# T2 and the late weight pieces reordered ahead of the own keys, attention one pair earlier

## The diff under test

T2's sums are made on VectorE before the own key weights, its high part is cast on ScalarE before the second row square and the own keys, and the casts and subtractions of the late pieces are interleaved with those of T1 and T3. The last late piece is loaded ahead of the constants. The copies of the turned queries move up on VectorE, and they and the own values now wait for T4's sum, since they write over the raw pieces. The four attention units go from pairs 2 to 5 to pairs 1 to 4, and their outputs are turned in pairs 3 and 5 instead of 4 and 6.

```diff
--- before.py
+++ after.py
@@ -436,7 +436,7 @@
 
         att_unit = [(b, mm) for b in range(OWN) for mm in range(2)]
 
-        FIRST_ATT = 2
+        FIRST_ATT = 1
 
         def att_of(s):
             return s - FIRST_ATT if 0 <= s - FIRST_ATT < len(att_unit) else None
@@ -558,9 +558,9 @@
             load_kv1(3)
             load_vk2(1)
             load_vk2(2)
+            load_vk2(3)
             sp.dma_start(cst[:, C_CAUSAL:], consts[:, C_CAUSAL:]).then_inc(const_in, 16)
             sp.dma_start(sink[:, :], sinks.partition_broadcast(P)).then_inc(const_in, 16)
-            load_vk2(3)
             load_rows(2)
             load_a1(0)
             load_b1(0)
@@ -1014,6 +1014,7 @@
             def keep_rv(t):
                 act.wait_ge(unit_done, unit(RV, t))
                 act.wait_ge(t2_lo, 1)
+                act.wait_ge(t4_made, 1)
                 nc.scalar.copy(v_own[:, t, :], own_bank(RV, t)[:, :]).then_inc(rv_read, 1)
 
             def gain_b(s, half):
@@ -1142,22 +1143,23 @@
             keep_turned_aq(1)
             keep_gate(2)
             keep_gate(3)
-            for j in range(HALF_KT):
-                vk2_high(j)
-                if j == 1:
-                    t13_high(0)
+            vk2_high(0)
+            vk2_high(1)
+            t13_high(0)
+            vk2_high(2)
+            t13_high(1)
             keep_rq(0)
+            vk2_high(3)
             keep_rq(1)
-            t13_high(1)
+            t13_high(2)
             x_square(2)
-            t13_high(2)
             t13_high(3)
-            keep_rk(0)
-            x_square(3)
-            keep_rk(1)
             gain_b(0, 0)
             gain_b(0, 1)
             t2_high()
+            x_square(3)
+            keep_rk(0)
+            keep_rk(1)
             keep_akav(2)
             x_square(4)
             left_high("P1", 0)
@@ -1402,6 +1404,8 @@
             def keep_turned(n):
                 kind, t = TURNS[n]
                 dve.wait_ge(turned, n + 1)
+                if kind == "rq":
+                    dve.wait_ge(t4_made, 1)
                 if kind == "ak":
                     last = nc.vector.tensor_copy(ak_t[:, :], ps_turn[:, 0:3 * P])
                 else:
@@ -1551,27 +1555,30 @@
             for j in range(HALF_KT):
                 kv1_low(j)
                 t1_make(j)
-            for j in range(HALF_KT):
-                t3_make(j)
+            t3_make(0)
+            t3_make(1)
             vk2_low(0)
             vk2_low(1)
+            t3_make(2)
             t13_low(0)
             vk2_low(2)
             vk2_low(3)
+            t3_make(3)
+            t13_low(1)
+            for j in range(HALF_KT):
+                t2_make(j)
             own_weights(0)
             own_weights(1)
-            t13_low(1)
             row_var(2)
             t13_low(2)
             t13_low(3)
-            for j in range(HALF_KT):
-                t2_make(j)
+            t2_low()
             row_var(3)
-            t2_low()
             pair_scales(0)
             make_s1(0)
             t4_make()
             scale_a(0, 0)
+            keep_turned(2)
             left_low("P1", 0)
             left_low("P5", 0)
             make_s3(0)
@@ -1579,14 +1586,13 @@
             scale_a(0, 1)
             left_low("P6", 0)
             t4_low()
-            keep_turned(2)
             row_var(4)
             left_low("P2", 0)
             make_s4(0)
+            keep_turned(3)
             row_var(5)
+            left_low("P7", 0)
             pair_scales(1)
-            keep_turned(3)
-            left_low("P7", 0)
             for s in range(PAIRS):
                 nxt, late_pair, u = s + 1 < PAIRS, s == PAIRS - 1, att_of(s)
```

## The computation

```python
h = rms_norm(x, g_pre)
proj = jnp.einsum('bsd,dc->bsc', h, w_in)          # 1024 -> 3328 columns
rq, rk, rv, rg, aq, ak, av, ag = jnp.split(proj, bounds, axis=-1)
ret = retention(rq, rk, rv) * jax.nn.silu(rg)      # 4 heads of 128, chunks of 128 rows;
                                                   # state = decay * state + (k * zeta)^T v; GroupNorm per head
att = swa_sink_attention(aq, ak, av, sinks) * jax.nn.silu(ag)
                                                   # 8 query heads, 2 kv heads of 64, window 128, ALiBi, sinks
out = jnp.einsum('bsc,cd->bsd', jnp.concatenate([ret, att], axis=-1), w_out)
return x + rms_norm(out, g_post)
```

## Where the time went without the edit

| | before |
|---|---|
| time, median of 3 (us) | 301.87 |
| profiled execution, its own time / span of its slowest core (us) | 300.95 / 299.2 |
| TensorE matmul busy (us) | 281.5 (94%) |
| VectorE busy (us) | 194.0 (65%) |
| ScalarE busy (us) | 158.3 (53%) |
| TensorE share of the chain that ended last | 69% |
| DMA share of that chain | 13% |
| spans of the 8 cores (us) | 296.1 to 299.2 |

### Profiler output for the unedited kernel

How to read it: one execution, slowest core, us unless ns; L and a number is a source line. 1 busy time by engine, 2 the same in 40 slices (tenths; PEclk the granted TensorE clock), 3 DMA queues, 4 the chain that set the end, 5 groups by cost and what they waited for, 6 DMA issues and landing times.

```text
span 299.2 us, 4937 instructions; the slowest of 8 cores (296.1 to 299.2 us)
## 1 busy us (share of the span) xinstructions
PE 281.5 (94%) x1401; PEld 235.5 (79%) x1401; DVE 194.0 (65%) x414; ACT 158.3 (53%) x350; POOL 17.8 (6%) x25
## 2 busy tenths in 40 slices
PE   8999999999385999999999999999999999999992
PEld 7888888888264878888888888888798888789881
DVE  2768468779289466657667856946956773827543
ACT  4767696872934365567376447528507544233030
POOL 0000100006002001001001000100100000001100
PEclk9999999999958899999999999999999999999998
DMA  7999999931223043323323321222113004643403
GB/s 159 302 323 336 320 317 311 290 139 51 71 73 105 15 161 107 104 74 105 107 70 104 88 60 49 106 90 70 39 35 113 29 13 158 187 136 84 128 1 140
DMA packets 15065, 38.69 MB, mean 129 GB/s; under 512 B 1856, under 2 KB 1984, under 8 KB 15040
## 3 DMA queue, kind: packets, MB, share of 16 engines
q1 hardware_dynamic: 14896, 38.39, 40.6%
q10 hardware_dynamic: 144, 0.00, 0.0%
HBM read 37.34 MB, written 1.05 MB: 128 GB/s over the span
## 4 chain that ended last, share of the span: by engine, by line
PE 69%; DMA 13%; ACT 6%; issue 5%; DVE 3%; SPq 2%; DVEq 0%; ACTq 0%; POOLq 0%
PE proj L738 46%; PE proj L836 7%; DMA biased<-w_blocks 5%; DMA late<-w_lates 5%; PE ps_state L681 4%; DMA stage<-first 3%; PE proj L779 3%; PE proj L632 2%; PE ps_pair L753 1%; SPq L463 1%; ACT w_sb L958 1%; PE ps_turn L675 1%; DVE w_sb L1241 1%; ACT w_sb L1115 1%; ACT stage L926 1%
## 5 line engine op out<-in xcount | busy, mean ns | idle before, releaser
L738 PE MATMUL proj<-w_sb,x_sb 128*128 128x512 f32 x588 | 141.2, 396 | 0.3 <-ACT tok L1074 0.3
L738 PEld LDWEIGHTS proj<-w_sb,x_sb 128*128 128x128 f32 x588 | 109.7, 190 | 23.2 <-issue 0.8
L632 PE MATMUL proj<-w_sb,x_sb 128*128 128x512 f32 x240 | 57.3, 400 | 0.0
L632 PEld LDWEIGHTS proj<-w_sb,x_sb 128*128 128x128 f32 x240 | 46.1, 194 | 9.7
L1050 ACT CAST x_sb<-stage 128x512 fp32r<-128x512 f32 x35 | 21.1, 623 | 45.7 <-DVE stage L1343 45.7
L1373 DVE TENSOR_TENSOR x_sb<-stage,x_sb 128x512 fp32r<-128x512 f32 x35 | 23.6, 686 | 21.3 <-ACT x_sb L1050 21.3
L604 POOL TENSOR_TENSOR rs<-zs,minus_half 128x1 f32<-128x1 f32 x16 | 14.4, 910 | 197.4 <-DVE zs L1303 197.4
L1343 DVE SCALAR_TENSOR_TENSOR stage<-stage,gain,proj 128x128 f32<-128x128 f32 x48 | 13.4, 342 | 12.3 <-PE proj L703 12.3
L1024 ACT ACTIVATE stage<-stage,gain 128x128 f32<-128x128 f32 x56 | 17.8, 396 | 1.8 <-DMA stage<-x_turned 1.8
L926 ACT ACTIVATE stage<-stage 128x1024 f32<-128x1024 f32 x16 | 17.1, 1068 | 0.3 <-DMA stage<-x_rows 0.2
L1373 DVE TENSOR_TENSOR x_sb<-s_sb,x_sb 128x512 fp32r<-128x512 f32 x14 | 9.7, 692 | 7.5 <-ACT x_sb L1050 6.6
(11 more groups left out here) (164 smaller groups left out, 357.8 us busy)
## 6 DMA issues: line engine op xcount, KB each, us to landing
stage<-x_rows SPq DMA_DIRECT2D x18, 512.0 KB, 3.8
stage<-x_turned SPq DMA_DIRECT2D x28, 256.0 KB, 2.9
late<-first SPq DMA_DIRECT2D x8, 256.0 KB, 5.8
stage<-w_blocks SPq DMA_DIRECT2D x4, 512.0 KB, 10.2
late<-w_lates SPq DMA_DIRECT2D x4, 512.0 KB, 11.1
stage<-w_out_att SPq DMA_DIRECT2D x4, 512.0 KB, 4.1
stage<-w_out_ret SPq DMA_DIRECT2D x4, 512.0 KB, 3.5
stage<-first SPq DMA_DIRECT2D x6, 256.0 KB, 8.5
```

What stands on the lines that cost most here:

```text
L632: mm = nc.tensor.matmul(own_bank(b, t)[:, :], x_part(t, xp, k), w_part(b, wp, k), start=(k == 0 and xp + wp == 0), stop=(k == KT - 1 and x ...
L738: mm = nc.tensor.matmul(bank[:, :], left(g, xp)[:, k, :], w_sb[:, RIGHT_SLOT[p], wp, k, :], start=(p in ("P1", "P5", "P2") and k == 0 and ...
```

## Forecast, written ahead of the run

The prediction took TensorE to bound the kernel, working 281.5 of 299.2 us. Its terms, 6.4 + 3.0 - 3.0 + 2.0 - 0.5 = 7.9 us gained, gave 294.0 us, range 290.5 to 298.5.

## On the chip

Run time went down by 3.8%.

The changed kernel took 290.18 us, the median of four runs (290.02 to 290.36), beside 301.84 us for the kernel before in its four runs: a ratio of 0.9621, with a 95% interval of 0.96 to 0.9643. That is 11.7 us less.

A forecast was written before the change was run, and what follows sets the result against it.

The forecast's parts named there:

- The late diag: Between own projections and first pair: T2 cast starts near 69 us, diag ready near 76 us, removing TensorE's 6.4 us wait.
- The query copies: At the turning bank: the first query copy moves ahead of the first left operands, so TensorE's 3.0 us wait goes.
- the chain behind the diag: Diag to second query copy: VectorE's 15 us less one wait, TensorE's about 10; new wait of about 3 us.
- the clock: Around the stall the clock fell by a fifth over 20 us; shorter waits credited with half of that, 2 us.
- The attention: Attention moved by one pair: about 0, perhaps -0.5 us for a fuller VectorE in pair 1.
- The feared renewal of the stall: Pairs 1 and 2: late left operands and delayed keys give back 9 us, ending at 303 us; chance of slower 0.04.
- The load: Ahead of the first pair: the last late piece comes in ahead of the constants; no size of its own given.

## Afterwards

### Why the prediction was right on the direction and too small on the gain

**The main cause.** The time went from the stretch between the own projections and the first pair: the turn of the first own keys, called the marker here, came 11.7 us earlier (88.61 against 100.30 us). It stands at the end of one path on VectorE, and two moves shortened that path. One is ScalarE's cast of T2 ahead of the own keys, which T2's earlier sums made possible: the diag that VectorE makes behind it came 8.5 us earlier (74.63 against 83.09 us). With the cast alone put back the diag was late again on all cores (81.0 to 82.5 us), and the kernel gave back 5.9 us (ratio 0.9817 instead of 0.9621). The other is VectorE's two copies of the turned queries moved up: from the diag to the marker it is 13.4 to 14.1 us on the eight cores, where it was 17.1 to 17.8. With the copies alone put back it was 17.1 to 17.3 us, and the kernel gave back 3.3 us (0.9731). With both put back, the marker came at 98.0 to 99.2 us on the four cores that ran at the higher clock, where the kernel before has 97.4 to 100.3: the two add, and nothing else in the change moved the marker. Behind the marker the changed kernel loses 0.9 us, by the earlier attention.

**The late diag.** The prediction said that VectorE's diag stood behind T2's low half, and that behind ScalarE's T2 cast at 78.36 us; that the cast would start near 69 us and the diag be ready near 76 us, so that the 6.4 us wait would go. The cast started at 68.33, the diag at 74.63 us, and the wait went. With the cast put back, it started at 75.77, the diag at 81.46, and TensorE waited 4.37 us. This step was right. What it did not name is that the cast needs T2's sums: the last of them ended at 68.16 us, just ahead of the cast, where it had ended at 74.08. VectorE's subtraction of 2048 columns, the link in the middle, took 2.28 us. The Trainium skill, "VectorE: DVE Perf Modes", in the section on the TRN2 errata, gives a float32 tensor_tensor add as (N+151)/0.96 ns, which makes 2291 ns; the trace agrees.

**The query copies.** The prediction said that moving the first copy up would remove the 3.0 us wait. It did: nothing waits there in the changed kernel, and with the copies put back TensorE waited 3.64 us.

**The first step that failed in size: the chain behind the diag.** The prediction took VectorE's 15 us from the diag to the second query copy, set them against 10 us of TensorE's, took one wait out, and expected a new wait of 3 us. The wait came where expected, but measured 1.4 us. From the diag to that copy VectorE needed 15.2 us before (83.09 to 98.24) and 13.0 us after (74.63 to 87.67). It also started well ahead of TensorE: the diag had been ready for 2.8 us when TensorE came to the spreading matmul, and in that time VectorE made T4's sum (2.28 us). So from the spreading matmul to the copy it is 14.6 us before and 10.0 us after, 4.7 us less. Of that, 2.0 us are T4's sum, now made beside TensorE's own work: the scaling of the a rows follows the spreading matmul by 0.51 us instead of 2.46. The other 2.7 us lie between that scaling and the second copy, 9.45 us instead of 12.15: the copy no longer stands behind pair 1's scales (0.7 us, and 0.96 us of wait for GpSimd ahead of them), and the first copy, moved up, fills time in which VectorE had waited for a cast of ScalarE (1.0 us of such waits before, 0.2 after).

**The second: the clock.** The prediction credited 2 us, half of what the 10 us means showed. In 2 us stretches the granted clock of the kernel before was at half (0.50, the lower of its two levels, 1.2 and 2.4 GHz) from 83 to 85 us, behind the wait of 6.4 us, at 1.00 from 89 to 91, and at 0.50 again from 97 to 99, behind the wait of 3.0 us. With both waits gone neither fall came: 1.00 from 85 to 105 us, through the new wait of 1.4 us. RV's second half took 5.70 us instead of 7.54, the first product 3.02 instead of 4.34. From the spreading matmul to the marker TensorE, without its wait, took 9.5 us instead of 13.6, which is 4.1 us shorter. The Trainium skill, "TensorE: Matmul & The Clock Gate", in the section "What's actually happening", says that the throttled state is the default and activity releases it, which agrees: filling the 6.4 us wait of the old kernel with matmuls gave RV's second half its 5.70 us.

Most of these 4.1 us are not time won, as VectorE's path sets the marker. In the old kernel with its waits filled, three cores had the full clock throughout, and the marker came 16.1 us after the diag; on the five where only RV's second half had it, it was 17.2 us, as in the kernel before. So there the product's clock was worth 1.1 us and RV's nothing. With the cast alone put back, RV's second half ran slow (6.5 to 7.9 us), and the marker still came 13.4 us after the diag: TensorE's later arrival only came off its wait for the second copy.

**The sum.** On TensorE's own account the terms measured up to the marker are 6.4 (wait) + 3.0 (wait) - 1.4 (new wait) + 4.1 (clock) - 0.5 (it arrives 0.5 us later at the spreading) = 11.6 us; unrounded it is the 11.7 by which the marker moved. Without its term for the attention the forecast had 6.4 + 3.0 - 3.0 + 2.0 = 8.4 us. Two terms were mis-sized: the new wait by 1.6 us and the clock by 2.1 us. They are not independent: a slower TensorE would have waited less. The forecast had also used the clock twice over, in different sizes: its 10 us for TensorE is the length at the full clock (9.5 us measured), while its sum credited half the clock. The attention took 0.9 us instead of 0.5, which leaves 10.8 us, the difference of the spans and of the profiled executions; the rest to the 11.7 us of the medians is that the profiled execution of the kernel before was 0.9 us faster than its median.

**The attention.** The prediction gave it 0 to -0.5 us, for a fuller VectorE. The sign was right and the size low. With the units put back to pairs 2 to 5 the ratio was 0.9597 (0.9554 to 0.964), no different from 0.9621, but the traces tell them apart: from the marker to the end it is 199.5 to 199.8 us on the eight cores of the changed kernel, and 198.7 to 198.8 us with the units put back, on the seven cores whose clock held. A wait of 1.0 us of TensorE for VectorE's mask comes and goes with it. So the change would be about 0.9 us better without this part. The feared renewal of the stall, which would have ended at 303 us, did not come.

**The load.** That the last late piece, loaded ahead of the constants, helped the early diag was part of the forecast's picture. With it put back the diag and the marker came as early as in the changed kernel (73.7 to 74.7 and 87.5 to 88.3 us). The kernel before had waited 2.05 us for this piece, yet with the load put back the piece is cast at 61.02 us without a wait: ScalarE's list, not the landing, had become the limit.

### What to carry to other kernels

When a wait of TensorE ends on a short operation, follow that engine's list upwards to the long cast or sum that it stands behind, and ask which of them the wait needs; here two places in the lists of ScalarE and VectorE were worth nearly 4% of the time with no work removed, once the sums that the cast reads had moved ahead of it. Count the chain from the event that restarts it, item by item, and take out what the earlier start lets run beside the other engine's work, instead of carrying its old length over. A lowered clock and a late buffer in the same stretch don't add: see which of them sets each next event before crediting either. And where a part of a change is too small for the times, compare the cores' traces from a common marker on: that showed a loss of 0.9 us that the intervals hid.

### What was not expected of the hardware

- The clock fell behind waits shorter than 2 us in one case and held through longer ones in others, so the length of the wait alone did not decide it. Waits of 1.4 to 1.9 us, on the eight cores of the changed kernel, left the granted clock at 0.995 to 0.999 over the span. With the cast put back, one core waited 1.89 us and then showed 0.83 from 95 to 105 us, with the product behind it at 4.55 us instead of 3.0. With the attention put back, the slowest core waited 2.3 us and showed 0.83 from 85 to 95 us, with that product at 4.08 us, while another core of the same execution waited 2.62 us and stayed at 1.00.
- In the kernel with filled waits, seven cores waited 2.3 to 2.4 us ahead of the first product. On five the product then ran slow (4.2 to 4.6 us, clock 0.83 from 95 to 105 us on the core shown), on two it took 3.0 us at a clock of 1.00. On all eight cores of the kernel before (2.6 to 4.1 us) and of the one with the copies put back (3.6 to 4.5 us) the clock fell behind this wait.
